# Moving the bonus product of an RWKV-7 mixer to another engine and another place in a one-core Trainium2 block

### Which function is being tuned?

```python
def rwkv7_mixer(p, mu, ..., k_k, k_a, r_k, ln_w, ln_b):
    p = p + mu * (centred_shift(p) - p)
    r, k, v, wl_f, wl_b, al_f, al_b, gl = _split(p, RWKV_SPLITS)
    w = jnp.stack([decay(w0_f, wl_f, w2_f), decay(w0_b, wl_b, w2_b)])
    a = jax.nn.sigmoid(jnp.stack([a0_f + al_f @ a2_f, a0_b + al_b @ a2_b]))
    g = jax.nn.sigmoid(gl) @ g2
    kk = heads(k * k_k)
    kk = kk / jnp.maximum(jnp.sqrt(jnp.sum(kk * kk, axis=-1, keepdims=True)), 1e-12)
    k_dir = k * (1.0 + (a - 1.0) * k_a)
    b = kk * heads(a)
    y = rwkv7_bidir_scan(rh, heads(w), heads(k_dir), vh, kk, b)
    y = (y - mean) * lax.rsqrt(var + RWKV_GN_EPS)
    y = y.reshape(y.shape[:-2] + (RWKV_WIDTH,)) * ln_w + ln_b
    bonus = jnp.sum(rh * heads(k_dir[0] + k_dir[1]) * r_k, axis=-1, keepdims=True) * vh
    return (y + bonus.reshape(y.shape)) * g
```

### Which lines change?

- `headk` (the head mask times r_k, made by POOL) is gone. POOL no longer multiplies `kds` by r; DVE multiplies it by r and r_k in four operations of 128x256, after the backward direction's start matrices. The bonus matmuls read the plain head mask, and run in the backward `solved` at level 5, ahead of the value products, instead of before `solved(1)`.
- ACT signals `cum_exp` once for each direction, after the last of its five exponentials, instead of after each; POOL and DVE wait for that.
- POOL does `end_decays(0)` before the backward sums instead of after them, and no longer waits for `inv_start` before it multiplies the gate.
- DVE's shift 4 comes after kk is normalised instead of before.
- The output projection handles tile 0 whole (transposes, both column halves), then tile 1; before, the transposes of tile 1 stood between the halves of tile 0.

```diff
--- before.py
+++ after.py
@@ -251,7 +251,6 @@
         omka = sb("omka", [P, 4], stack=rw)
         mus = sb("mus", [P, 2, 15], stack=rw)
         bon = sb("bon", [P, TT, NH], stack=rw)
-        headk = sb("headk", [P, 4, 2], stack=rw)
         Pc = sb("Pc", [P, DIRS, 4 * NCH], stack=rw)
         Yr = xn[:, :, 0:W]
         flat1 = slot[1][:].rearrange("p a b -> p (a b)")
@@ -386,7 +385,6 @@
         gate_in = sem("gate_in")
         lora_act = sem("lora_act")
         kk_sq = sem("kk_sq")
-        rk_ready = sem("rk_ready")
         cum = sem("cum")
         cum_exp = sem("cum_exp")
         rw_ops = sem("rw_ops")
@@ -1070,6 +1068,8 @@
                     if l < NLEV:
                         products(d, base + inv_at["mq", l], (l - 2) // 2, (l - 2) % 2, 1)
                     if l == NLEV - 1:
+                        if d:
+                            bonus()
                         if d == 0:
                             S_.landed(pe, S_.at["vt"] + 1)
                         V.landed(pe, base + inv_at["mq", l])
@@ -1143,12 +1143,12 @@
 
             def bonus():
 
-                pe.wait_ge(rk_ready, 1)
+                pe.wait_ge(kk_sq, 2)
                 b = S_.claim(pe, S_.at["rw1_bonus"])
                 for t in range(TT):
                     for k in range(4):
                         last = mm(b[:, t * NH + 2 * k:t * NH + 2 * k + 2], kds[:, k, t * P:t * P + P],
-                                  headk[:, k, :])
+                                  cst("headones")[:, 0:128:64])
                 last.then_inc(S_.filled, 1)
 
             def mixed_half(t, c, ks):
@@ -1201,27 +1201,19 @@
                 local(1, t)
             gates()
             other_half()
-            bonus()
             solved(1)
             states(1, lambda i: mixed_half(0, 0, range(4 + 2 * i, 6 + 2 * i)))
             for t, c in ((1, 0), (0, 1), (1, 1)):
                 mixed_half(t, c, range(4, 8))
-            def turn_tile(t):
-
+            for t in range(TT):
                 pe.wait_ge(tile_mixed, t + 1)
                 b = V.claim(pe, V.at["mixT"] + t)
                 for k in range(4):
                     last = nc.tensor.transpose(b[:, k * P:k * P + P], xn[:, t, k * P:k * P + P], ident)
                 last.then_inc(V.filled, 1)
-
-            turn_tile(0)
-            V.landed(pe, V.at["mixT"])
-            mixed_half(0, 0, range(4)).then_inc(wout.filled, 1)
-            turn_tile(1)
-            mixed_half(0, 1, range(4)).then_inc(wout.filled, 1)
-            V.landed(pe, V.at["mixT"] + 1)
-            for c in range(2):
-                mixed_half(1, c, range(4)).then_inc(wout.filled, 1)
+                V.landed(pe, V.at["mixT"] + t)
+                for c in range(2):
+                    mixed_half(t, c, range(4)).then_inc(wout.filled, 1)
 
             def out_proj(names, n):
                 for t in range(TT):
@@ -1973,12 +1965,10 @@
                 act.wait_ge(cum, d + 1)
                 end = 0 if d else CH - 1
                 AR, BK, BKh, c = ARd[d], BKd[d], BKhd[d], scad[d][2]
-                f(BKh[:, 0, :, :], BKh[:, 1, :, :], ACT.Exp, scale=-EXPM).then_inc(cum_exp, 1)
-                f(BK[:, 0, :, :], c.rearrange("p (a b) -> p a b", a=4), ACT.Exp, scale=EXPM).then_inc(cum_exp, 1)
-                f(AR[:, :, :, 0, :], BK[:, 1, :, :].rearrange("p k (t c) -> p k t c", t=TT), ACT.Exp,
-                  scale=-EXPM).then_inc(cum_exp, 1)
-                f(AR[:, :, :, 1, :], c.rearrange("p (k t c) -> p k t c", k=4, t=TT), ACT.Exp,
-                  scale=-EXPM).then_inc(cum_exp, 1)
+                f(BKh[:, 0, :, :], BKh[:, 1, :, :], ACT.Exp, scale=-EXPM)
+                f(BK[:, 0, :, :], c.rearrange("p (a b) -> p a b", a=4), ACT.Exp, scale=EXPM)
+                f(AR[:, :, :, 0, :], BK[:, 1, :, :].rearrange("p k (t c) -> p k t c", t=TT), ACT.Exp, scale=-EXPM)
+                f(AR[:, :, :, 1, :], c.rearrange("p (k t c) -> p k t c", k=4, t=TT), ACT.Exp, scale=-EXPM)
                 f(Pc[:, d, :].rearrange("p (g k) -> p k g", k=4),
                   c.rearrange("p (k g s) -> p k g s", k=4, s=CH)[:, :, :, end], ACT.Exp,
                   scale=-EXPM).then_inc(cum_exp, 1)
@@ -2227,19 +2217,15 @@
             pool.wait_ge(shifted, 3)
             keys(0, kds[:, :, :])
             pool.sem_inc(rw_kd, 1)
-            pool.wait_ge(tables_in, 32)
-            own(mul(headk[:, :, :], cst("headones")[:, 0:128:64].unsqueeze(1).to_broadcast([P, 4, 2]),
-                    pcol("r_k", 0, 4).unsqueeze(2).to_broadcast([P, 4, 2])))
             pool.wait_ge(cum_exp, 1)
             mul(BKh[:, 1], BKh[:, 0], kds[:, :, :]).then_inc(rw_kd, 1)
-            pool.wait_ge(cum_exp, 3)
             mul(BK[:, 1], BK[:, 0], kds[:, :, :]).then_inc(rw_kd, 1)
             pool.wait_ge(shifted, 5)
-            pool.wait_ge(cum_exp, 4)
             own(mul(AR[:, :, :, 1, :], AR[:, :, :, 1, :], by_tile(pT[:, 0:4, :])))
             pool.wait_ge(rw_kd, 3)
             own.settle()
             pool.sem_inc(rw_side, 1)
+            end_decays(0)
             pool.wait_ge(rw_summed, 8)
             c, w, a_ = [by_four(x) for x in scad[1]][2], by_four(scad[1][0]), by_four(scad[1][1])
             by_chunk = scad[1][2].rearrange("p (k s) -> p k s", s=CH)
@@ -2248,12 +2234,11 @@
                                   by_chunk[:, :, 0].unsqueeze(2).to_broadcast([P, 4 * NCH, CH]), by_chunk, ALU.subtract))
             own.settle()
             pool.sem_inc(cum, 1)
-            end_decays(0)
             keys(1, w)
             own(gps.tensor_tensor(kds[:, :, :], kds[:, :, :], w, ALU.add))
             pool.wait_ge(rw_ops, 1)
             do(mul(a_, a_, kk[:, :, :]))
-            pool.wait_ge(cum_exp, 10)
+            pool.wait_ge(cum_exp, 2)
             own(mul(ARd[1][:, :, :, 0, :], ARd[1][:, :, :, 0, :], by_tile(kk[:, :, :])))
             own(mul(ARd[1][:, :, :, 1, :], ARd[1][:, :, :, 1, :], by_tile(pT[:, 0:4, :])))
             own(mul(BKd[1][:, 1], BKd[1][:, 0], w))
@@ -2261,17 +2246,14 @@
             own.settle()
             own(mul(BKd[1][:, 0], BKd[1][:, 0], a_))
             own(mul(BKhd[1][:, 0], BKhd[1][:, 0], a_))
-            own(mul(kds[:, :, :], kds[:, :, :], pT[:, 0:4, :]))
             own.settle()
             pool.sem_inc(rw_side, 1)
-            pool.sem_inc(rk_ready, 1)
             V.landed(pool, V.at["rw0_s"] + 1)
             end_decays(1)
             over_tiles = lambda r: r.unsqueeze(1).to_broadcast([P, TT, W])
             heads = lambda x: x.rearrange("p t (h c) -> p t h c", h=NH)
             pool.wait_ge(rows_in, 16)
             S_.landed(pool, S_.at["rw1_gate"] + 1)
-            pool.wait_ge(inv_start, 4)
             mul(gain_, gate_, over_tiles(row("ln_w"))).then_inc(rw_folded, 1)
             S_.landed(pool, S_.at["rw1_bonus"])
             for t in range(TT):
@@ -2545,13 +2527,13 @@
                    by_chunk, ALU.subtract))
             own.settle()
             dve.sem_inc(cum, 1)
-            shift(4)
             rooted_("kk")
             do(vec.reciprocal(kkn, kkn))
             do(tt(flat(kk[:, :, :]), flat(kk[:, :, :]), kkn, ALU.mult))
+            shift(4)
             dve.wait_ge(rw_kd, 1)
             do(tt(sca[:, 1, :], sca[:, 1, :], flat(kk[:, :, :]), ALU.mult))
-            dve.wait_ge(cum_exp, 3)
+            dve.wait_ge(cum_exp, 1)
             own(tt(AR[:, :, :, 0, :], AR[:, :, :, 0, :], kk[:, :, :].rearrange("p k (t c) -> p k t c", t=TT), ALU.mult))
             dve.wait_ge(rw_kd, 3)
             own(tt(flat(BKh[:, 0]), flat(BKh[:, 0]), sca[:, 1, :], ALU.mult))
@@ -2586,6 +2568,12 @@
                     signal(tt(XT[:, t], tiled(cst("eye2"), NH), XT[:, t], ALU.subtract), inv_start, 2 * d + t + 1)
                 if d == 0:
                     sums(1)
+                else:
+                    dve.wait_ge(rw_side, 2)
+                    for k in range(4):
+                        own(stt_(kds[:, k, :], pT[:, k, :], pcol("r_k", k), kds[:, k, :], ALU.mult, ALU.mult))
+                    own.settle()
+                    dve.sem_inc(kk_sq, 1)
                 base = V.at[f"rw{d}_inv"]
                 for l in range(2, NLEV + 1):
                     for t in range(TT):
```

### What did one profiled run look like?

How to read it: one execution, slowest core, us unless ns; L and a number is a source line. 1 busy time by engine, 2 the same in 40 slices (tenths; PEclk the granted TensorE clock), 3 DMA queues, 4 the chain that set the end, 5 groups by cost and what they waited for, 6 DMA issues and landing times.

```text
span 2235.0 us, 29164 instructions
## 1 busy us (share of the span) xinstructions
PE 1966.9 (88%) x12678; PEld 1026.9 (46%) x12678; DVE 726.2 (32%) x1463; ACT 260.6 (12%) x453; POOL 75.5 (3%) x52
## 2 busy tenths in 40 slices
PE   7999967677666588899999886999999999999988
PEld 5789842222222165577676644334334333333322
DVE  4485544333333366312334663001102111221102
ACT  2241111111111106201000011000000000000000
POOL 0044000000000000000000110000000000000000
PEclk9999988777888789999999996999999999999999
DMA  6201369999999732234332004999999999999995
GB/s 236 104 7 41 151 277 431 431 430 430 430 431 431 332 121 113 117 128 179 145 128 113 1 1 196 430 431 420 406 407 378 423 431 430 430 430 430 430 430 234
DMA packets 50981, 645.11 MB, mean 289 GB/s; under 512 B 8192, under 2 KB 10496, under 8 KB 12064
## 3 DMA queue, kind: packets, MB, share of 16 engines
q1 hardware_dynamic: 50848, 643.17, 68.6%
HBM read 642.10 MB, written 1.05 MB: 288 GB/s over the span
## 4 chain that ended last, share of the span: by engine, by line
PE 73%; DMA 15%; DVE 7%; issue 3%; ACT 1%; SPq 0%; POOLq 0%; POOL 0%; DVEq 0%; ACTq 0%
PE ps L841 70%; DMA slot<-in_moe_w_up 15%; DVE xn L2299 1%; PE ps L1462 1%; DVE hact L2299 1%; DVE hT L2299 1%; DVE dense_part L3387 1%; DVE x_sb L2306 0%; PE ps L850 0%; PE ps L1579 0%; ACT hact L1897 0%; DVE sg L2299 0%; DVE Rf L2550 0%; DVE xn L2303 0%; DMA x_sb<-in_x 0%
## 5 line engine op out<-in xcount | busy, mean ns | idle before, releaser
L841 PE MATMUL ps<-slot,xgT 128*32 128x512 f32 (+2 forms) x2368 | 404.0, 664 | 82.8 <-DMA slot<-in_moe_w_up 40.9
L841 PE MATMUL ps<-hT,slot 128*128 128x256 f32 (+1 forms) x1408 | 313.5, 385 | 2.5 <-DVE hT L2299 2.5
L841 PEld LDWEIGHTS ps<-hT,slot 128*128 128x128 f32 (+1 forms) x1408 | 269.4, 192 | 47.8 <-issue 7.4
L841 PEld LDWEIGHTS ps<-slot,xgT 128*32 128x32 f32 (+2 forms) x2368 | 130.2, 132 | 348.0 <-issue 329.5
L841 PE MATMUL ps<-slot,xgh 128*64 128x512 f32 x1120 | 256.2, 600 | 7.9 <-DMA slot<-in_moe_w_up 5.7
L841 PE MATMUL ps<-slot,hTs 128*64 128x512 f32 (+2 forms) x1232 | 253.5, 596 | 0.9 <-DVE hTs L2859 0.9
L841 PEld LDWEIGHTS ps<-slot,hTs 128*64 128x64 f32 (+2 forms) x1232 | 80.4, 132 | 166.6 <-issue 166.6
L841 PEld LDWEIGHTS ps<-slot,xgh 128*64 128x64 f32 x1120 | 77.0, 137 | 149.3 <-issue 140.6
L841 PE MATMUL ps<-slot,hT 128*128 128x512 f32 (+1 forms) x320 | 141.1, 598 | 3.0 <-ACT hT L1897 3.0
L1897 ACT ACTIVATE sgx<-ps 64x512 f32<-64x512 f32 (+2 forms) x56 | 33.2, 593 | 733.0 <-PE ps L841 733.0
L2299 DVE TENSOR_TENSOR hsb<-ps,sgx 64x512 f32<-64x512 f32 (+2 forms) x56 | 38.8, 693 | 236.2 <-ACT sgx L1897 145.3
(11 more groups left out here) (398 smaller groups left out, 1673.5 us busy)
## 6 DMA issues: line engine op xcount, KB each, us to landing
slot<-in_moe_w_up SPq DMA_DIRECT2D x88, 2048.0 KB, 18.5
slot<-in_moe_w_gate SPq DMA_DIRECT2D x88, 2048.0 KB, 15.7
slot<-in_moe_w_down SPq DMA_DIRECT2D x88, 2048.0 KB, 19.1
slot<-in_dffn_w_gate SPq DMA_DIRECT2D x7, 2048.0 KB, 7.7
slot<-in_dffn_w_up SPq DMA_DIRECT2D x7, 2048.0 KB, 13.0
slot<-in_dffn_w_down SPq DMA_DIRECT2D x7, 2048.0 KB, 7.5
slot<-in_w_in_tiles SPq DMA_DIRECT2D x6, 2048.0 KB, 8.2
slot<-in_att_w_in SPq DMA_DIRECT2D x3, 2048.0 KB, 11.8
```

Of the source, the lines that this page charges most:

```text
L841: return nc.tensor.matmul(o, l, r, start=start, stop=stop)
```

### How fast was the old version?

| | |
|---|---|
| median of 3 runs | 2241.88 us |
| lowest and highest | 2236.75, 2242.93 us |
| time of the profiled execution | 2236.75 us |
| its span | 2235.0 us |
| mean granted TensorE clock | 0.938 of full speed |
| busy: PE / DVE / ACT / POOL | 1966.9 / 726.2 / 260.6 / 75.5 us |
| longest parts of the chain that ended last | PE 73%, DMA 15%, DVE 7%, issue 3% |

### What was predicted before the run?

The prediction took one chain of short matmuls and DVE or ACT steps between them, in the RWKV mixer and output projection, to set the end. Terms of 1.1, 1.0 and 0.7 us summed to plus 2.8: 2244 us, range 2238 to 2249.5.

### Faster or slower?

Change in run time: +0.65%.

The changed kernel took 2255.3 us (median of 4 runs, 2254.86 to 2256.77) against 2242.1 us for the kernel before in the same comparison: a ratio of 1.0065, with a 95% interval of 1.0047 to 1.0083. The interval lies wholly above 1: the change is slower, by 13.2 us between the medians and by some 15 us by the ratio, where 2.8 us were forecast.

The account below looks back on a forecast made before the run.

Parts of the forecast that it names:

- The rest should be free: GpSimd's lost early forward starts (up to 3 us), shift 4 behind the reciprocal and GpSimd's earlier backward finish would cost nothing.
- DVE's four kds products: After the backward start matrices: four DVE operations of 0.44 us put DVE's next step some 1.1 us later.
- the three added terms: DVE's kds products, moved bonus matmuls and reordered projection, in the RWKV mixer and output projection: plus 2.8 us together.
- the bonus matmuls behind the last masked product: Before the value products: 1.8 us of matmuls move where PE idles only 0.79 us, plus 1.0 us.
- the projection: Output projection: tile 0 finished before tile 1 is transposed, so ACT's copy of tile 1 stands open, plus 0.7 us.
- a delay of the stage is carried to the end: Behind the output projection, expert weight DMA issues only once it is done, so delay reaches the end almost one for one.

### Why was the prediction wrong?

**The main cause.** The change is slower mainly because it put GpSimd products that read SBUF beside DVE operations with two SBUF inputs, on the path that sets the end, and the two kinds exclude each other. That is 8.3 of the 14.8 us by which the stage ended later; the stage's end is read from the first DMA issue behind the output projection, that of the router weights, at 309.09 instead of 294.27 us. In the forward direction four DVE operations (kk, the first of shift 4, AR and BKh) grew from 1.68, 0.69, 1.23 and 1.22 us to 2.17, 2.73, 3.25 and 2.92 us, 6.3 us together; in the backward direction one grew from 0.69 to 2.67 us. With the forward part alone put back (a signal after each exponential, shift 4 ahead of the reciprocal, the decays of the chunk ends behind the backward sums) the ratio to the kernel before fell from 1.0065 to 1.0028, and the four operations went back to their old lengths. With write-only memsets in place of two of the GpSimd products, at the same places, DVE's operations beside them took 1.21 and 0.69 us instead of 2.92 and 2.67. So it is not the order or GpSimd being busy that holds them up, but products that read SBUF. The Trainium skill says this on its page "SBUF — State Buffer", section "Who interferes with whom": a DVE instruction with two SBUF inputs contends with a GpSimd instruction that reads SBUF, not with one that only writes, and the second to come is blocked until the first is done. This case's traces agree: DVE's AR product, 1.23 us by itself, ended 1.08 us behind GpSimd's product at 135.46 us and so took 3.25.

**"The rest should be free": the step that failed.** The prediction put the forward part at nothing, since DVE works there without a pause and only the order of its work changes, and since GpSimd's second product would still be done (near 129 us) before DVE's BKh asks for it (131.87). That check of dependencies came out (the product was done at 130.01 us, BKh began at 136.47), but the sum of DVE's work did not stay the same: it grew by 6.3 us. What mattered was what runs beside what. Before, two of GpSimd's three forward products lay under DVE's reciprocal, which has one SBUF input and took 6.55 us both there and after the change, where GpSimd's first product lay beside its last 1.2 us only. The later signal moved them 3 us on, to its end; shift 4, moved behind the reciprocal, held GpSimd's third product back until DVE was at its own products; the early `end_decays(0)` added a fourth. Put alone into the kernel before, in one run each, the later signal delayed DVE's last forward product (BK) by 2.7 us and the moved shift by 1.9 us. The profile before had one hint: kk took 1.68 us and ended 1.08 us behind GpSimd's product at 128.36, while operations of its form took 1.23.

**The gate product without its wait was not priced.** The prediction named the four products on DVE as the only addition between the start matrices and the inversion (1.1 us; measured 1.1 us). GpSimd's product of the gate with ln_w, no longer held back by its wait for `inv_start`, ran beside the last start matrices and added 2.0 us. With a wait for DVE's four kds products, which put it beside DVE operations that read PSUM, the blocked operation went back from 2.67 to 0.69 us, and two of those PSUM-reading operations took 1.29 us, as without it. The time, at a ratio of 1.0037 with an interval of 1.0023 to 1.0051, is not clearly apart from the changed kernel's.

**TensorE's clock was not in the sum.** The kernel before runs the mixer from 136 to 260 us at a granted clock of 1.00, the 2.4 GHz level. After the change PE waited 5.10 us (forward) and 3.12 us (backward) for DVE, and stretches ran at 0.50, the 1.2 GHz level, so that the mean was 0.57 from 140 to 144 us, 0.72 from 220 to 232 us and 0.83 from 250 to 260 us. The first cost the path nothing that can be read: the last start matrix of the backward direction came 6.3 us late, no more than DVE's chain. The other two cost 1.9 us at the second level of the backward inversion and 1.5 us at the value products, and the router's 32 matmuls behind the stage took 6.20 instead of 3.66 us. Where the stretches fall changes from kernel to kernel: with the forward part put back the value products were at full clock; with the gate product made to wait they were too, but the forward part was at 0.50 for 4 us, and level 2 was slow (126 matmuls in 5.19 us) behind waits of 1.14 and 1.40 us. With the memsets PE's wait in the forward part was 3.40 instead of 5.10 us, those at level 2 were again 1.13 and 1.40 us, and no half clock followed in the stage. The Trainium skill's page "TensorE: Matmul & The Clock Gate", section "Part 1: The HAM clock gate", says that an idle engine falls to half clock and that the number of slow matmuls varies from run to run; the trace agrees with the fall behind waits (5.10 us, then 0.57 from 140 to 144 us). Which wait is followed by half clock is not settled here: the value products slowed down with no wait ahead of them, and one wait of 2.04 us, at level 2 of the forward inversion, is in all eight kernels and was followed by 125 matmuls in 3.88 us in four of them and in 5.43 us in the other four. So the 3.4 us are measured, but that they follow from the blocking is argued and not shown.

**What was right.** The mechanisms of the three added terms held, and nearly their sizes: 1.1 us forecast and 1.1 measured for DVE's four kds products, 1.0 and 1.0 for the bonus matmuls behind the last masked product, 0.7 and 0.95 for the projection, where PE now waits 0.69 us for ACT's copy of tile 1 as well. The 0.95 us stood also in the kernel with the bonus and the gate product put back. The forecast that a delay of the stage is carried to the end held in the changed kernel: the stage ended 14.8 us late, the weights of the attention layer, behind the whole expert stage, were issued 17.2 us later (781.42 against 764.22), the difference being mostly the router's slow matmuls, and the span grew by 16.3 us. One for one is only rough, though: with shift 4 moved alone the stage ended 3.6 us late and the span grew by 8.0 us, with the memsets it was 8.3 us and 4.1 us.

**The sum.** The stage's 14.8 us are 8.3 of blocking (6.3 and 2.0), 3.4 of half clock, and 3.1 of the three terms that were forecast at 2.8. The range to 2249.5 us had no room for the first two.

### What carries over to other kernels?

Before moving work between DVE and GpSimd, or loosening a semaphore between them, lay their timelines side by side and mark DVE operations with two SBUF inputs and GpSimd operations that read SBUF: on a chain that sets the end they must not lie beside each other. In these runs GpSimd's products cost nothing beside a long one-input DVE operation (the reciprocal) or beside DVE operations that read PSUM. A wait that no dependency needs may be what keeps two such operations apart. And a kernel whose matmuls ran at full clock may lose some of it once its timing changes: here 3.4 us in the stage and 2.5 us at the router.

### What did the runs show of the hardware?

- Blocked operations of both engines took turns: DVE's kk waited for GpSimd's BKh, GpSimd's next product (3.33 instead of 2.35 us) waited for kk, and DVE's next operation (2.73 instead of 0.69 us) waited for that product. Behind shift 4 the same began again: GpSimd's AR product (3.38 us), DVE's AR (3.25 us), GpSimd's GT (2.67 instead of 1.90 us), DVE's BKh (2.92 us).
- The row of a blocked operation shows the wait as busy time (3.25 us for 1.23), with no idle time and no releaser, so that neither the view of waits nor the chain names the other engine.
- Two GpSimd memsets of 128x1024, 1.96 us together, cost a DVE product beside them nothing: 1.21 us in the one place, 0.69 us in the other.
